# Exponent row term as an activation bias, and beta v as one VectorE product, in a gated DeltaNet trunk

### Which function is being tuned?

```python
def chunked_gated_delta_rule(q, k, v, g, beta):      # chunks of 64, float32
    kb, vb = k * beta[..., None], v * beta[..., None]
    g = jnp.cumsum(g.reshape(b, h, n, c), axis=-1)
    decay = jnp.where(incl, jnp.exp(g[..., :, None] - g[..., None, :]), 0.0)
    a_mat = jnp.where(strict, einsum('bhnid,bhnjd->bhnij', kb, k) * decay, 0.0)
    u = triangular_solve(I + a_mat, vb); w = triangular_solve(I + a_mat, kb * exp(g))
    qk = jnp.where(incl, einsum('bhnid,bhnjd->bhnij', q, k) * decay, 0.0)
    # scan over chunks: v_new = u - w s;  o = q_dec s + qk v_new;  s = s * exp(g_last) + k_dec^T v_new

def reference(x, ...):            # x (8, 2048, 1024) float32
    for i in range(2):            # layer 0: gated DeltaNet (8 key heads, 16 value heads of 128)
        h = rms_norm(x, pre_norm_w[i])                       # layer 1: gated short convolution
        y = gated_deltanet_mixer(h, ...) if i == 0 else short_conv_mixer(h, ...)
        x = x + rms_norm(y, post_norm_w[i])
    return x
```

### What does the change do?

The row term no longer goes through TensorE: it stays a float32 number of each token and head (`brow`, 128 partitions), and ScalarE adds it as the bias of the exponential, which is cut into one instruction for each head. `onehot` and a third of the columns of `stg` and `spl` go away. `vscale` moves from ScalarE (four copies with a scale) to VectorE (one product with a broadcast beta). The four engine programs of the loop are put in a new order; the loop variable is cut at another point, so that it runs to NW + 3 with four windows named, and the stages that closed a turn now open the next one. In the new order ScalarE's functions that need a table (Ln; Exp; Silu) form seven groups in a turn where there were eight.

```diff
@@ pe_program, ee
-                mm(pbank(b), R[:, t0:t0 + 128], onehot[kh][:], True, False)
                 mm(pbank(b).rearrange("p (a b) -> p a b", b=128), ident[:], emask[:].unsqueeze(1).to_broadcast([128, 4, 128]),
-                   False, False)
+                   True, False)
@@ act_program, eexp
-                act(ex[x % 2][:], gbank(("e", n, c, kh)), AF.Exp).then_inc(gfree(("e", n, c, kh)), 1)
+                for h in range(2):
+                    cols = slice(256 * h, 256 * h + 256)
+                    i = act(ex[x % 2][:, cols], gbank(("e", n, c, kh))[:, cols], AF.Exp,
+                            bias=brow[wof(n) % 2][:, cc_(n, c), 2 * kh + h:2 * kh + h + 1])
+                i.then_inc(gfree(("e", n, c, kh)), 1)
@@ act_program
-            def vscale(n, c):
-                e.wait_ge(S("tr_mm"), 2 * n + c + 1)
-                if n >= 1:
-                    e.wait_ge(S("v_mm"), 2 * (n - 1) + c + 1)
-                pr = gbank(("tr", n, c)).bitcast(BF16)
-                for h in range(4):
-                    col = 4 * grp(n) + h
-                    i = act(bv[:, 4 * c + h, :], pr[:, (2 + h) * 128:(3 + h) * 128], AF.Copy,
-                            scale=beta[:, chk(n, c), col:col + 1])
-                i.then_inc(gfree(("tr", n, c)), 1)
@@ dve_program
+            def vscale(n, c):
+                e.wait_ge(S("ktv"), 2 * n + c + 1)
+                if n >= 1:
+                    e.wait_ge(S("v_mm"), 2 * (n - 1) + c + 1)
+                tt(bv[:, 4 * c:4 * c + 4, :], v3(gbank(("tr", n, c)).bitcast(BF16)[:, 256:768]),
+                   beta[:, chk(n, c), 4 * grp(n):4 * grp(n) + 4].unsqueeze(2).to_broadcast([128, 4, 128]),
+                   ALU.mult).then_inc(gfree(("tr", n, c)), 1)
@@ pool_program, columns
                 if w > 1:
                     freed(e, ("ks", 2 * w - 3, 1))
+                    freed(e, ("kk", 2 * w - 3, 1))
...
-                e.tensor_tensor(out=s4(stg, 0), in0=kb(lk), in1=hk(cg), op=ALU.subtract)
-                e.tensor_tensor(out=s4(stg, 1), in0=hk(clb), in1=kb(lk), op=ALU.add)
-                done(e.tensor_copy(out=stg[:, :, 8:12], in_=hd(cg)))
+                done(e.tensor_tensor(out=brow[k][:].rearrange("p c (k h) -> p c k h", h=2), in0=kb(lk), in1=hk(cg),
+                                     op=ALU.subtract))
+                e.tensor_tensor(out=s4(stg, 0), in0=hk(clb), in1=kb(lk), op=ALU.add)
+                done(e.tensor_copy(out=stg[:, :, 4:8], in_=hd(cg)))
@@ pool_program, start
-                    for kh in range(2):
-                        put(onehot[kh][:], 0.0)
-                        for a in range(3):
-                            o2 = onehot[kh][:].rearrange("p (a b) -> p a b", a=2)
-                            pick(o2, o2, [[-1, 2], [0, 256]], NE, 1.0, -(32 * a + 2 * kh), 1)
@@ the loop of all four engines (each order rewritten; the start of ScalarE's is shown)
-            for s in range(NW + 2):
-                w0, w1, w2 = s, s - 1, s - 2
+            for s in range(NW + 3):
+                w0, w1, w2, w3 = s, s - 1, s - 2, s - 3
+                if 1 <= w1 < NW:
+                    tap3(8 * w1 + 6)
+                if 0 <= w1 < NW:
+                    stats(w1)
+                if 0 <= w2 < NW:
+                    gexp(2 * w2 + 1, 0)
+                    ktv_copy(2 * w2 + 1, 0)
+                    x_up(2 * w2 + 1, 2)
+                    osquare(2 * w2, 0)
...
```

More of the change, by code:

```diff
@@ L77, in build_program @@
         emask = gb_("emask", [128, 128], BF16)
-        onehot = [gb_(f"onehot{k}", [96, 512], BF16) for k in range(2)]
+        brow = [gb_(f"brow{k}", [128, 4, 4]) for k in range(2)]
         sel = gb_("sel", [96, 8, 128], BF16)
@@ L91, in build_program @@
         rk = gb_("rk", [128, 4, 2])
-        stg = gb_("stg", [128, 4, 12])
-        stm = gb_("stm", [128, 4, 12])
+        stg = gb_("stg", [128, 4, 8])
+        stm = gb_("stm", [128, 4, 8])
         spl = gb_("spl", [128, 4, 96], BF16)
@@ L430, in pe_program @@
             e.wait_ge(S("const_ready"), 1)
-            for s in range(NW + 2):
-                w0, w1, w2 = s, s - 1, s - 2
+            for s in range(NW + 3):
+                w0, w1, w2, w3 = s, s - 1, s - 2, s - 3
                 if 0 <= w2 < NW:
-                    m_lv(2 * w2 + 1, 6)
-                    ytr(2 * w2, 0)
+                    m_lv(2 * w2 + 1, 2)
+                    o_prod(2 * w2, 0)
+                if 1 <= w1 < NW:
+                    css_one(w1, 3)
+                if 0 <= w2 < NW:
+                    gg(2 * w2 + 1, 0)
+                    q_lv(2 * w2 + 1, 2)
+                    x_lv(2 * w2 + 1, 2)
+                if 1 <= w1 < NW:
+                    c_half(8 * w1 + 7, 0)
+                    c_half(8 * w1 + 7, 1)
+                if 0 <= w2 < NW:
+                    m_lv(2 * w2 + 1, 3)
+                    z_half(2 * w2, 1, 0)
+                    z_half(2 * w2, 1, 1)
+                if 0 <= w1 < NW:
+                    rows(w1)
+                if 0 <= w2 < NW:
+                    x_lv(2 * w2 + 1, 3)
+                    q_lv(2 * w2 + 1, 3)
+                    ks(2 * w2, 1)
+                if 0 <= w1 < NW:
+                    ee(2 * w1, 0, 0)
+                if 0 <= w3 < NW:
+                    ytr(2 * w3 + 1, 1)
+                if 0 <= w2 < NW:
+                    m_lv(2 * w2 + 1, 4)
+                if 0 <= w1 < NW:
+                    ee(2 * w1, 0, 1)
+                if 0 <= w2 < NW:
+                    vv(2 * w2, 1)
+                    q_lv(2 * w2 + 1, 4)
+                if 0 <= w1 < NW:
+                    kk(2 * w1, 0)
+                if 0 <= w2 < NW:
+                    x_lv(2 * w2 + 1, 4)
+                if 0 <= w1 < NW:
+                    ee(2 * w1, 1, 0)
+                if 0 <= w2 < NW:
+                    gg(2 * w2 + 1, 1)
+                    s_prod(2 * w2, 1)
+                if 0 <= w1 < NW:
+                    ee(2 * w1, 1, 1)
+                if 0 <= w2 < NW:
+                    m_lv(2 * w2 + 1, 5)
+                    o_prod(2 * w2, 1)
+                if 0 <= w1 < NW:
+                    kk(2 * w1, 1)
+                if 0 <= w2 < NW:
+                    ytr(2 * w2, 0)
+                    ktr(2 * w2 + 1, 1)
+                    q_lv(2 * w2 + 1, 5)
+                    x_lv(2 * w2 + 1, 5)
+                if 0 <= w1 < NW:
+                    ee(2 * w1 + 1, 0, 0)
@@ L439, in pe_program @@
                 if 0 <= w2 < NW:
+                    m_lv(2 * w2 + 1, 6)
+                if 0 <= w1 < NW:
+                    ee(2 * w1 + 1, 0, 1)
+                    x0(2 * w1)
+                if 0 <= w2 < NW:
+                    z_half(2 * w2 + 1, 0, 0)
+                    z_half(2 * w2 + 1, 0, 1)
                     q_lv(2 * w2 + 1, 6)
+                if 1 <= w0 < NW:
+                    c_half(8 * w0 + 1, 0)
+                    c_half(8 * w0 + 1, 1)
                 if 0 <= w1 < NW:
-                    x0(2 * w1)
+                    m_lv(2 * w1, 1)
+                if 0 <= w2 < NW:
+                    ks(2 * w2 + 1, 0)
+                if 1 <= w0 < NW:
+                    c_half(8 * w0 + 2, 0)
+                    c_half(8 * w0 + 2, 1)
+                if 0 <= w1 < NW:
+                    x_lv(2 * w1, 1)
+                    q_lv(2 * w1, 1)
+                if 0 <= w2 < NW:
+                    vv(2 * w2 + 1, 0)
+                    ytr(2 * w2, 1)
+                if 0 <= w1 < NW:
+                    kk(2 * w1 + 1, 0)
+                    m_lv(2 * w1, 2)
+                if 0 <= w2 < NW:
+                    s_prod(2 * w2 + 1, 0)
+                    o_prod(2 * w2 + 1, 0)
+                if 0 <= w1 < NW:
+                    x_lv(2 * w1, 2)
+                    q_lv(2 * w1, 2)
                 if 0 <= w2 < NW:
@@ L482, in pe_program @@
                 if 0 <= w1 < NW:
+                    gg(2 * w1, 0)
+                    ee(2 * w1 + 1, 1, 1)
+                    ktr(2 * w1, 0)
+                    m_lv(2 * w1, 4)
                     gg(2 * w1, 1)
[L484 to L489, removed]
                 if 0 <= w2 < NW:
@@ L493, in pe_program @@
                     kk(2 * w1 + 1, 1)
+                if 0 <= w2 < NW:
+                    o_prod(2 * w2 + 1, 1)
+                if 0 <= w1 < NW:
                     x_lv(2 * w1, 4)
@@ L504, in pe_program @@
                 if 0 <= w1 < NW:
+                    m_lv(2 * w1, 5)
+                    ktr(2 * w1, 1)
+                    q_lv(2 * w1, 5)
                     x_lv(2 * w1, 5)
-                    q_lv(2 * w1, 5)
-                    ktr(2 * w1, 1)
-                    ks(2 * w1, 0)
+                    z_half(2 * w1, 0, 0)
+                    z_half(2 * w1, 0, 1)
+                    m_lv(2 * w1, 6)
                 if 1 <= w0 < NW:
@@ L512, in pe_program @@
                 if 0 <= w1 < NW:
-                    m_lv(2 * w1, 6)
+                    q_lv(2 * w1, 6)
                     x0(2 * w1 + 1)
[L515 to L520, removed]
+                    ks(2 * w1, 0)
```

(212 more changed lines are left out.)

205 lines of the change are left out of this document (20 added, 185 removed).

### Where does the old version spend its time?

How to read it: one execution, slowest core, us unless ns; L and a number is a source line. 1 busy time by engine, 2 the same in 40 slices (tenths; PEclk the granted TensorE clock), 3 DMA queues, 4 the chain that set the end, 5 groups by cost and what they waited for, 6 DMA issues and landing times.

```text
span 1722.8 us, 43502 instructions; the slowest of 8 cores (1715.5 to 1722.8 us)
## 1 busy us (share of the span) xinstructions
PE 1529.6 (89%) x13500; PEld 862.0 (50%) x13500; DVE 1051.3 (61%) x1657; ACT 1015.4 (59%) x2254; POOL 955.6 (55%) x1705
## 2 busy tenths in 40 slices
PE   1657999889998999899998869989999999999997
PEld 1335556556665566556655534444444444444443
DVE  1637788889888888788888635564443344434221
ACT  3647899899999999899999843441111111111211
POOL 6647777777777777877677532233334333333233
PEclk9869999999999999999999979999999999999999
DMA  8231210100000010200003334445441221211242
GB/s 198 87 50 17 36 27 2 20 9 2 2 2 2 2 27 10 32 14 3 2 3 51 51 75 135 125 129 114 74 74 30 45 45 30 49 25 25 86 150 107
DMA packets 33533, 84.75 MB, mean 49 GB/s; under 512 B 3872, under 2 KB 4128, under 8 KB 33312
## 3 DMA queue, kind: packets, MB, share of 16 engines
q0 software_dynamic: 20496, 37.82, 14.0%
q1 hardware_dynamic: 12816, 44.15, 8.0%
HBM read 103.00 MB, written 16.78 MB: 70 GB/s over the span
## 4 chain that ended last, share of the span: by engine, by line
PE 54%; issue 13%; ACT 10%; DVE 9%; POOL 9%; DMA 2%; POOLq 1%; DVEq 0%; ACTq 0%; SPq 0%
PE psum L219 52%; DVE cacc L1001 4%; ACT L661 2%; ACT sc_t L661 2%; POOL xs L1649 2%; POOL rk L1398 1%; PE psum L220 1%; DMA AQ<-x 1%; DVE Mb L1002 1%; DMA wn<-pre_norm_w 1%; DVE U L1001 1%; ACT grow L661 1%; ACT kq L661 1%; DVE yb L1001 1%; ACT vn L661 1%
## 5 line engine op out<-in xcount | busy, mean ns | idle before, releaser
L1001 DVE SCALAR_TENSOR_TENSOR cacc<-psum,gcw,cacc 128x512 f32<-128x512 f32 x384 | 285.2, 746 | 22.7 <-ACT cacc L661 11.2
L219 PE MATMUL psum<-yT,scwa 128*128 128x512 bf16 x1024 | 225.2, 382 | 1.2 <-ACT yT L968 1.2
L219 PE MATMUL psum<-yT,gw 128*128 128x512 bf16 x1024 | 222.3, 379 | 0.0
L661 ACT ACTIVATE scrB<-psum 128x512 f32<-128x512 f32 x64 | 38.2, 597 | 289.8 <-PE psum L219 289.7
L219 PE MATMUL psum<-hT,yT 128*128 128x512 bf16 x768 | 190.6, 393 | 4.5 <-POOLq L170 2.6
L1001 DVE SCALAR_TENSOR_TENSOR U<-psum,E_l,U 128x512 bf16<-128x512 f32 x192 | 142.9, 744 | 63.5 <-PE psum L219 61.2
L661 ACT ACT_TABLE_LOAD x131 | 168.1, 1283 | 20.7 <-PE psum L219 13.4
L219 PEld LDWEIGHTS psum<-yT,scwa 128*128 128x128 bf16 x1024 | 100.9, 99 | 123.6 <-issue 5.0
L1002 DVE TENSOR_TENSOR sc_cu<-psum,scrA 128x512 f32<-128x512 f32 x64 | 44.3, 692 | 191.0 <-PE psum L219 188.4
L219 PEld LDWEIGHTS psum<-yT,gw 128*128 128x128 bf16 x1024 | 100.0, 98 | 121.0
L1002 DVE TENSOR_TENSOR Mb<-psum,mask 128x512 bf16<-128x512 f32 x192 | 132.1, 688 | 40.4 <-PE psum L219 37.1
(11 more groups left out here) (171 smaller groups left out, 3613.4 us busy)
## 6 DMA issues: line engine op xcount, KB each, us to landing
xs<-x SPq DMA_DIRECT2D x16, 512.0 KB, 4.4
scwa<-w_sc POOLq DMA_DIRECT2D x32, 256.0 KB, 6.4
mid<-xs SPq DMA_DIRECT2D x16, 512.0 KB, 5.3
xs<-mid SPq DMA_DIRECT2D x16, 512.0 KB, 3.2
gw<-w_sc POOLq DMA_DIRECT2D x32, 256.0 KB, 6.4
out<-xs SPq DMA_DIRECT2D x16, 512.0 KB, 2.6
AQ<-x SPq DMA_DIRECT2D x8, 512.0 KB, 6.6
yT<-x SPq DMA_DIRECT2D x8, 512.0 KB, 7.9
```

What stands on the lines that cost most here:

```text
L219: mm = lambda out, l, r, start=True, stop=True: e.matmul(out, lhsT=l, rhs=r, start=start, stop=stop)
L661: act = lambda out, i, f, **kw: e.activation(out=out, in_=i, func=f, **kw)
L1001: stt = lambda o, a, s, b, op0, op1: e.scalar_tensor_tensor(out=o, in0=a, scalar=s, in1=b, op0=op0, op1=op1)
```

### How fast was the old version?

| | before |
|---|---|
| median of 3 runs | 1734.1 us (1731.28 to 1841.35) |
| profiled execution, its own time | 1724.65 us |
| profiled span, slowest core | 1722.8 us (cores 1715.5 to 1722.8) |
| PE busy | 1529.6 us (89%), 13500 matmuls |
| DVE busy | 1051.3 us (61%), 1657 instructions |
| ACT busy | 1015.4 us (59%), 2254 instructions |
| POOL busy | 955.6 us (55%), 1705 instructions |
| loads of ScalarE's function tables | 131, 168.1 us, mean 1283 ns |
| granted TensorE clock, mean of the core | 0.972 |

### What was predicted before the run?

VectorE, busy 50.0 us at 94% of a turn, was taken to bound the DeltaNet loop: 53.2 us a turn, 2.1 less. Sixteen turns give 34 us, GpSimd's shorter setup perhaps 1 to 2 more: 1698 us, range 1674 to 1722.

### What happened to the run time?

The edit cost 1.1% of the run time.

| | before | after |
|---|---|---|
| time, median | 1732.85 us | 1749.32 us |
| profiled span, slowest core | 1722.8 us | 1745.6 us |
| PE busy | 1529.6 us | 1513.0 us |
| DVE busy | 1051.3 us | 1093.4 us |
| ACT busy | 1015.4 us | 945.9 us |

The changed kernel is slower: the ratio to before is 1.0114, with an interval (95%) of 1.0076 to 1.0152. Some executions of any of these kernels fall into a slower state (1841.35 us before and 1833.0 us after, one of six each); the ratios, and the profiles, are of the other executions alone. Work moved nearly as the diff says, and the time went the other way.

What follows compares the result with a forecast made beforehand.

Steps and rivals of the forecast that it cites:

- The sum: DeltaNet loop turn: with PE's 4.5 us of gaps kept, PE busy 47.8 us gives a turn of 52.3 us.
- PE's saving: DeltaNet loop, TensorE: eight row-term matmuls gone, 3.0 us a turn, busy time falling from 50.8 to 47.8 us.
- The price of the matmul: DeltaNet loop, TensorE: each row-term matmul counted at 0.380 us, eight a turn, 3.0 us.
- The price of the split: DeltaNet loop, ScalarE: a pair of half exponentials at most 0.80 us against 0.641 whole, at most 1.3 us more a turn.
- The limit that was set on VectorE: DeltaNet loop: VectorE, 50.0 us busy, becomes the busiest engine; at 94% busy the turn is 53.2 us.
- The rival in the forecast: DeltaNet loop: beta products delay the solve's updates on VectorE, new order loses PE's gain; turn about 56 us, time 1745 us.
- forecast 46.7: DeltaNet loop, ScalarE: busy time a turn falls from 51.3 to 46.7 us.
- forecast 50.0: DeltaNet loop, VectorE: busy time a turn rises from 47.3 to 50.0 us with four products, 2.7 us.
- forecast 47.8: DeltaNet loop, TensorE: busy time a turn falls from 50.8 to 47.8 us.
- forecast 0.682: DeltaNet loop, VectorE: each of four beta products a turn costs 0.682 us, 2.7 us in all.
- forecast 4.6: DeltaNet loop, ScalarE: sixteen beta copies gone, 0.29 us each, 4.6 us a turn; busy time falls from 51.3 to 46.7 us.
- two table loads went and not one: DeltaNet loop, ScalarE: the forecast had one of eight table loads a turn go, 1.28 us.

### Why was the prediction wrong?

The forecast was 1698 us (1674 to 1722), 2% faster. Measured were 1749.32 us against 1732.85, a ratio of 1.0114.

The kernels in one table: the ratio of times to the kernel before on the same chip, and the length of fifteen turns of the loop in the profile (mean of the eight cores) with its difference to before.

| kernel | ratio (95%) | fifteen turns | difference |
|---|---|---|---|
| before | 1 | 836.5 us | |
| before, row-term matmul left out, nothing in its place | 0.996 (0.9944 to 0.9975) | 831.1 us | -5.4 us |
| before, row term as bias of a split exponential | 1.0105 (1.009 to 1.012) | 852.6 us | +16.1 us |
| before, beta v as a VectorE product | 1.0091 (1.0071 to 1.0111) | 854.2 us | +17.7 us |
| before, both operations in the old order | 1.016 (1.0145 to 1.0175) | 864.2 us | +27.7 us |
| changed | 1.0114 (1.0076 to 1.0152) | 861.4 us | +24.9 us |
| changed, product cut to an eighth of its columns | 1.0147 (1.0129 to 1.0166) | 861.9 us | +25.4 us |
| changed, exponentials whole and without bias | 1.0073 (1.0055 to 1.0091) | 850.5 us | +14.0 us |
| new order, old operations put back by hand | 1.0406 (1.0388 to 1.0423) | 904.2 us | +67.7 us |
| changed, GpSimd's weight loads behind the statistics | 1.0063 (1.0039 to 1.0087) | 846.2 us | +9.7 us |

**The main cause.** The work that the change takes away did not set the length of a turn, and what it put in its place did in part. In the kernel before, leaving out the eight row-term matmuls of every turn, with nothing in their place, made it only 0.4% faster. The row term as bias, which takes out the same matmuls but splits each exponential, was 1.05% slower than before: the split exponential ate the gain and 1% more. Beta v as a VectorE product alone was 0.9% slower than before, although over fifteen turns it takes 53.9 us of work from ScalarE and adds only 35.0 to VectorE. Both together in the old order were 1.6% slower, so the loss does not need the new order. In the changed kernel two costs were measured alone. With GpSimd's weight loads issued behind the statistics and not ahead of them, 15.2 us of the 24.9 were gone; with the exponentials whole, 10.9 us. The two would make up the whole loss if they add up; they were not undone together, so that is not shown. By the ratios they are 0.5% and 0.4%, less sure, as the changed kernel's ratio has an interval of 0.4% to either side. The new order apart from its loads did help: with the loads put right the turns took 846.2 us, where the same operations in the old order took 864.2.

**The step that failed: work removed was taken as time.** The sum kept PE's gaps at 4.5 us a turn and let PE's saving through. The gaps grew instead. Over fifteen turns on core 3 PE stood outside its busy time for 84.1 us before, 91.3 us with the row-term matmul left out, 110.8 us with the bias alone, and 121.9 us in the changed kernel. The engines run in fixed orders and wait for one another; a ScalarE that has less to do waits longer for PE (31.4 us ahead of the convolution copies from 400 to 800 us, 10.4 us before). The clock does not explain this: in the seventh turn, at the full granted clock in both kernels, PE was busy 1.4 us less and the turn was 56.3 us, not 55.4.

**The price of the matmul was too high as well.** The forecast took the mean duration, 0.380 us, eight times: 3.0 us a turn. But these matmuls overlap. Timeline of PE before (start us, us, engine, line, what):

```profile
465.27 0.38 PE L219 MATMUL psum<-onehot,rowsT 96*128 96x512 bf16 x1
465.49 0.38 PE L219 MATMUL psum<-emask,ident 128*128 128x512 bf16 x1
```

The next one starts 0.22 us later, so eight are worth 1.8 us at most. The group of the convolution's matmuls shows it on the page of before, busy time beside mean duration: 120.8 us for 512 matmuls is 0.24 us each, beside a mean of 0.379. The Trainium skill, in TensorE: Matmul & The Clock Gate (section "Wait — 56ns, not 53.3ns?"), gives 215.7 ns from start to start at 512 columns and 2.4 GHz; the trace agrees, with 0.22 us. But even the right price would not have saved the forecast: left out alone, the eight matmuls lowered PE's busy time by 0.9 us a turn, and only 0.4 us a turn came out as time.

**The price of the split was too low.** It was bounded by 1.3 us a turn, from a 256-column copy of 0.401 us. A half exponential with its bias took 0.430 us, so the turn's eight pairs cost 8 x (0.86 - 0.64) = 1.8 us. In the old order 1.3 us a turn came out as time: with the split and bias the fifteen turns of core 3 took 850.5 us, with only the row-term matmul left out 831.5 us. In the new order it was 0.8 us a turn (861.9 us against 850.1 with whole exponentials). The Trainium skill, in ScalarE: Activation LUTs (section "What ACT_TABLE_LOAD costs"), has an activation with a per-partition bias dearer than one with constants, and a fixed part in each. The trace agrees in direction: the half with its bias has a mean duration of 499 ns, well over half of the 641 ns of the whole without bias. No run here separates the bias from the fixed part.

**The limit that was set on VectorE is not one.** The forecast held that VectorE, at 94% of a turn of 53.2 us, would bound the turn; no row stood behind the 94%. It is 84% busy over the changed turns, and taking 26.0 us from its products over fifteen turns left the time where it was (861.9 us against 861.4, mean of the cores). The rival in the forecast, that the products stand in the solve's way and the new order loses what PE won, had the right sign and came near with 1745 us, a time outside the stated range. Its mechanism is not borne out for the changed kernel. In the old order PE waited 11.1 us in 400 for the product. In the changed kernel no such wait is in the list; PE's wait for the solve's masked products (`Mb`) did grow, from 1.5 us before to 8.3 us (both from 400 to 800 us), but it stayed at 8.3 us with the product cut to an eighth.

**What the forecast did not see.** The loop variable was cut at another point, and the call that issues GpSimd's weight loads stayed at the head of the loop. That puts eight load issues, 4.4 us of GpSimd, ahead of the first window's statistics, on which the first window's exponents wait. The first turn grew from 51.2 to 60.0 us at a granted clock of 0.78 (0.84 before); with the loads behind the statistics it took 49.5 us at 0.83. A later group of loads held up PE for 3.3 us in the ninth turn, and the tenth then ran at a granted clock of 0.95 where it had 1.00 with the loads moved. Over the fifteen turns of core 3 the same 9071 matmuls kept PE busy 740.0 us in the changed kernel and 733.2 us with the loads moved: of the 15.5 us that moving them gave there, 6.8 us are in PE's busy time.

**What held, and how far.** In the stretch from 400 to 600 us that the forecast was made from, a turn has 47.1 us of ACT (168.29 us of 200, at 56.0 us a turn; forecast 46.7) and 49.3 us of DVE (forecast 50.0); PE has 49.9 us (forecast 47.8) and fell by 0.9 us, not 3.0. The product took 0.685 us, forecast 0.682. ACT fell by 4.2 us, forecast 4.6, in part because two steps missed in opposite ways: two table loads went and not one (1.3 us), and the split cost more than its bound (0.5 us). What makes up the rest was not followed.

**What stays open.** Whether the loads and the split together are the whole loss, and why a ScalarE relieved of two table loads and sixteen copies a turn gives so little to an order made for it. The chain of waits there goes through all engines. In the old order VectorE's products were tried at one set of places only, so what they cost at better places is not known.

### What carries over to other kernels?

Where several in-order engines are 80 to 93% busy and wait for one another at every step, the sum of one engine's work says little. Price a removed instruction by leaving it out alone, and expect a fraction of it (here 0.4 us of 1.8). An added one can cost much of its time (0.8 and 1.3 us of 1.8 for the split exponential) or, elsewhere in the same kernel, none (VectorE's product in the new order): only the run that takes it out tells. Read the cost of a pipelined instruction from start to start, or as group busy time over count, and not from its mean duration. When a software-pipelined loop is cut at a new point, look at what stands at its head, in the first turn above all.

### What did the runs show of the hardware?

Two table loads went in a full turn, six in place of eight, and 103 loads in place of 131 in all. Timeline of ScalarE before, core 3, where the logarithm (`lnv`) has a load of its own and the exponential `grow` another one, at 466.77 us:

```profile
430.89 1.28 ACT L661 ACT_TABLE_LOAD   x1
432.19 0.18 ACT L661 ACTIVATE lnv<-psum 128x16 f32<-128x16 f32 x1
```

The changed kernel, core 3:

```profile
446.35 1.28 ACT L657 ACT_TABLE_LOAD   x1
447.65 0.18 ACT L657 ACTIVATE lnv<-psum 128x16 f32<-128x16 f32 x1
447.73 0.59 ACT L657 ACTIVATE grow<-psum 128x512 f32<-128x512 f32 x1
```

No load stands between the two: in the new order they are neighbours, and one table serves both. The Trainium skill, in ScalarE: Activation LUTs (section "Table sets: the hidden batching unit"), says that one set has both functions; the trace agrees, with one load of 1.28 us for the two.
